# Four output map steps of a state space layer, moved from VectorE to GpSimd

## The chip, the cores and the metric

One Trainium2 chip; the kernel runs on all 8 cores, each with its own share of the sequence. The metric is the device time of one execution, that of the slowest core, in microseconds.

## What is computed

One encoder layer on x (1, 2048, 1024), float32. The parts that matter here:

```python
h = rms_norm(x, g_norm_mix) * (1 + sc1) + sh1
u, p = split(h @ w_in)                      # 512 channels each
# u: 32 groups of 16 channels, each with a complex diagonal state of 64
lam_bar = exp(lam * dt)
state_t = lam_bar * state_{t-1} + b_bar @ u_t
y_t     = Re(c_mat @ state_t) + d * u_t
# then GELU and a gated linear; pooling on p; output projection; gated MLP with a width 3 convolution; RMSNorm
```

## The kernel before, in words

Each core owns 256 positions and works with windows of the 2048 positions up to its last one. The state recurrence is written in chunks of 8 positions. The input map `it` turns the 8 inputs of a chunk into a state, the output map `cl` turns a state into the 8 outputs: slot t of `cl` (128 partitions, 32 groups x 16 channels, 9 slots) is c times the t-th power of lam_bar. One map step makes one slot with three instructions on 128x512 float32: a product of the real parts of c with table x9 into the slot (L1039), a product of the imaginary parts with table y9 into a scratch tile (L1042), and their sum into the slot (L1051).

The state at the start of a core's own positions is a sum over all earlier chunks, weighted by powers of lam_bar. These powers are made in 16 rounds of two groups: `powers_parts` (L1008) makes two products (L1017, L1020) on 128x448, `powers_sum` (L1022) their sum (L1025) into one of three buffers `t_buf`. TensorE turns each round with four transposes (`flip_powers`, L1511, L1520) into a PSUM bank, and ScalarE copies it to the tile `e` (`e_copy`, L531). A round waits on VectorE until the round three before it has been turned. In this text, turn r and power r are round r of this.

The same stretch holds the input projection. It goes over 16 tiles of 128 rows, numbered 0 to 15 (`u_tile`, L1445): for each, ScalarE makes a rounded copy x_h (L473) and the squares, VectorE the remainder x_l (`x_low`, L938), TensorE 24 matmuls (L1461, L1462, L1468) and the sums of squares (L1408), VectorE the scaled result (`u_out`, L962). The turns are placed between the matmuls of tiles 10 to 15 by the table `ROUNDS` (L297). The order on VectorE is written out by hand: the loop at L1160 makes power r, and the table `behind` (L1155) names what else is done after each of them, the four early map steps (`early_map`, L1083) among them: step 0 behind power 4, then one each behind powers 6, 7 and 8. A step makes the products of the next step ahead of its own sum, so five instructions stand behind power 4, three behind 6, three behind 7 and one behind 8.

The early steps read c from tiles `c_in0`, loaded by the SyncE queue (L412) behind the load of x tile 11, once the pooling projection is through (p_mm 4). `c_in0` lies where the second half of `e` ends, so the copy of power row 12 (`e_copy(12)`, L537) waits until the four steps are done (`cl_first`). Two steps (7 and 8 of `cl`) lend their slots as scratch. `cl` also shares space with the scratch tiles of the input map, which VectorE makes just before the powers (`in_step`, semaphore it_ready). The other readers of `cl` come much later: `response` (L1604) on TensorE and slot 8 on GpSimd (L819).

GpSimd makes constants at the start; its next work in the kernel before are the rotations (L793), behind `t_flip` 16 and `u_mm` 16, that is, behind the last power's turn and the last input tile; then slot 8 of `cl`, then the pooling sums.

Of the kernel before, what the change touches and what calls it, by code (L numbers as in the profile page):

```python
# [21 lines left out]
ALU = mybir.AluOpType  # L22
ACT = mybir.ActivationFunctionType

P = 128
# [5 lines left out]
G, H, NS = 32, 16, 64  # L31
SSM_W = G * H
KS = SSM_W // P
CH = 8
# [61 lines left out]
def ring_units(j):  # L96

    before = [unit_v(j + 1)] if 0 < j < NF - 1 else [unit_d(NF - 1)] if j == NF - 1 else []
    behind = [unit_d(j)] if j < NF - 1 else []
    last = [unit_g(j + 2)] if j < NF - 2 else []  # L100
    return before, behind, last


class Chain:
# [5 lines left out]
    def mark(self, ins):  # L110

        self.n += 1
        ins.then_inc(self.sem, 1)
        return self.n

    def need(self, n):
        self.eng.wait_ge(self.sem, n)
# [5 lines left out]
def build(nc, I):  # L123
# [5 lines left out]
    def at(name, kib, shape, dtype=F32):  # L129
        size = int(np.prod(shape[1:])) * (2 if dtype == BF16 else 4)  # L130
        assert kib * 1024 + size <= LIMIT, name
        return nc.alloc_sbuf_tensor_at(name, list(shape), dtype, offset=base + int(kib * 1024))

    def sem(name):
        return ctx.enter_context(nc.semaphore(name))
# [22 lines left out]
    x9, y9 = (at(n, 26.5 + 1.125 * i, [P, CH + 1, G]) for i, n in enumerate(("x9", "y9")))  # L158
    pt = at("pt", 28.75, [P, 4, PT])
    c_in = [at(f"c_in{i}", 33.125 + 2 * i, [P, G, H]) for i in range(2)]  # L160
    c_in0 = [at(f"c_in0{i}", 195.75 + 2 * i, [P, G, H]) for i in range(2)]
    ut = at("ut", 15, [P, G, NC])

    def col(name, i=0, n=1):
        a = COLS[name][0] + i
        return cols[:, a:a + n]
# [14 lines left out]
    cl = at("cl", 133.75, [P, G, CH + 1, H])  # L181
# [76 lines left out]
    ang_ready, sin_ready, pow_ready, w_ready, tab_ready, it_ready = (sem(n) for n in (  # L258
        "ang_ready", "sin_ready", "pow_ready", "w_ready", "tab_ready", "it_ready"))
# [18 lines left out]
    ld_c0, cl_first, cl_last, rot_ready = (sem(n) for n in ("ld_c0", "cl_first", "cl_last", "rot_ready"))  # L278
# [35 lines left out]
    CL_DVE = 4  # L314
# [455 lines left out]
    @block.gpsimd  # L770
    def _(pool):
        chain = Chain(chain_g, pool)
        L, mark, need = chain.link, chain.mark, chain.need
        TT = Q.tensor_tensor

        def line(t, value, base):

            return Q.affine_select(out=t, in_=t, compare_op=ALU.not_equal, fill=value, base=base,
                                   pattern=[[-1, t.shape[1]]], channel_multiplier=1)

        Q.memset(ones[:], 1.0).then_inc(consts, 1)
        for t in (ident, swap, fold1, fold2):
            L(Q.memset(t[:], 0.0))
        line(ident[:], 1.0, 0).then_inc(consts, 1)
        L(line(swap[:], 1.0, -NS))
        line(swap[:], -1.0, NS).then_inc(consts, 1)

        L(line(fold1[:, 0:NS], 1.0, 0))
        line(fold1[:, 0:NS], -1.0, -NS).then_inc(consts, 1)
        L(line(fold2[:, NS:P], 1.0, 0))  # L790
        line(fold2[:, NS:P], 1.0, -NS).then_inc(consts, 1)

        def rotations(lev, tmp):  # L793

            w = 1 << lev
            src, dst = slice(0, w), slice(w, 2 * w)
            cw, sw = (t[:, DOUBLE[lev], :].unsqueeze(2).to_broadcast([P, G, w]) for t in (cs, sn))
            t1, t2 = (t[:, :, 0:w] for t in tmp)
            TT(ec[:, :, dst], ec[:, :, src], cw, ALU.mult)
            TT(t1, es[:, :, src], sw, ALU.mult)  # L800
            TT(es[:, :, dst], es[:, :, src], cw, ALU.mult)
            L(TT(t2, ec[:, :, src], sw, ALU.mult))
            ends = [TT(ec[:, :, dst], ec[:, :, dst], t1, ALU.subtract), TT(es[:, :, dst], es[:, :, dst], t2, ALU.add)]
            if lev == len(DOUBLE) - 1:
                for end in ends:
                    end.then_inc(rot_ready, 1)
            else:
                L(ends[1])

        pool.wait_ge(t_flip, 16)  # L810
        pool.wait_ge(sq_row, NTILE)
        pool.wait_ge(u_mm, NTILE)
        Q.tensor_copy(ec[:, :, 0], cs[:, DOUBLE[0]])
        L(Q.tensor_copy(es[:, :, 0], sn[:, DOUBLE[0]]))
        for lev in range(len(DOUBLE)):
            rotations(lev, turn_tmp)

        pool.wait_ge(ld_c, 32)
        pool.wait_ge(cl_first, CH - CL_DVE)  # L819
        for i in range(2):  # L820
            gs = slice(i * G // 2, (i + 1) * G // 2)
            out = cl[:, gs, CH, :]
            L(TT(out, c_in[0][:, gs], x9[:, CH, gs].unsqueeze(2).to_broadcast([P, G // 2, H]), ALU.mult))
            L(TT(map_tmp[:], c_in[1][:, gs], y9[:, CH, gs].unsqueeze(2).to_broadcast([P, G // 2, H]), ALU.mult))
            last = TT(out, out, map_tmp[:], ALU.add)
            if i == 0:
                L(last)
        last.then_inc(cl_last, 1)

        pool.wait_ge(cl_rest, CL_DVE)  # L830
        pool.wait_ge(cl_last, 1)
        pool.wait_ge(pt_ready, 1)
        pool.wait_ge(u_ev, NTILE)
        for w, win in enumerate(WINDOWS):
            if w == 2:
                pool.wait_ge(x_ready, 2)
            cur, sh, n = pt[:, w], 1, 0
            while sh < win:
                nxt, lo = pl[n % 2], 2 * sh - 1
                L(TT(nxt[:, lo:], cur[:, lo:], cur[:, lo - sh:PT - sh], ALU.add))  # L840
                cur, sh, n = nxt[:], sh * 2, n + 1
            edge = slice(PW, PW + max(WINDOWS))
            L(TT(cur[:, edge], cur[:, edge], col("inv_count", w * max(WINDOWS), max(WINDOWS)), ALU.mult))
            L(Q.tensor_scalar(cur[:, PW - HALO:PW], cur[:, PW - HALO:PW], 1.0 / win, None, ALU.mult))
            L(Q.tensor_scalar(cur[:, edge.stop:], cur[:, edge.stop:], 1.0 / win, None, ALU.mult))
            last = TT(pt[:, w, PW - HALO:], cur[:, PW - HALO:], pt[:, w, PW - HALO:], ALU.subtract)
            if w + 1 < len(WINDOWS):
                L(last)
        last.then_inc(pooled, 1)

    @block.vector
    def _(dve):
        chain = Chain(chain_v, dve)
        L, mark, need = chain.link, chain.mark, chain.need
        TT, TS, STT = V.tensor_tensor, V.tensor_scalar, V.scalar_tensor_tensor
# [177 lines left out]
        def map_steps(out, a, x, y, taus, tmp, ready):  # L1033

            parts = {}

            def products(i):
                t = taus[i]
                TT(out[:, :, t, :], a[0][:], x(t).unsqueeze(2).to_broadcast([P, G, H]), ALU.mult)  # L1039
                if i >= 2:  # L1040
                    dve.wait_ge(ready, i - 1)
                parts[i] = mark(TT(tmp[i % 2], a[1][:], y(t).unsqueeze(2).to_broadcast([P, G, H]), ALU.mult))  # L1042

            def step(i):
                if i == 0:
                    products(0)
                if i + 1 < len(taus):
                    products(i + 1)
                need(parts[i])
                t = taus[i]  # L1050
                TT(out[:, :, t, :], out[:, :, t, :], tmp[i % 2], ALU.add).then_inc(ready, 1)  # L1051

            return step
# [24 lines left out]
            TT(wim[:, 1:8], wim[:, 1:8], tb_, ALU.add).then_inc(w_ready, 1)  # L1078

        in_step = map_steps(it, b_in, lambda t: x8[:, CH - 1 - t], lambda t: y8[:, CH - 1 - t], range(CH), [t[:] for t in it_tmp], it_ready)  # L1080
        early_step = map_steps(cl, c_in0, lambda t: x9[:, t], lambda t: y9[:, t], range(CH - CL_DVE), [cl[:, :, t, :] for t in (7, 8)], cl_first)

        def early_map(i):  # L1083
            dve.wait_ge(ld_c0, 32)
            early_step(i)

        def diagonal():

# [62 lines left out]
        def pool_edge():  # L1151
            dve.wait_ge(p_ev, 4)
            TT(pt[:, :, 0:PW], pt[:, :, 0:PW], col("tok_valid", 0, PW).unsqueeze(1).to_broadcast([P, 4, PW]), ALU.mult).then_inc(pt_ready, 1)

        behind = {1: [(x_low, 11)], 3: [(x_low, 12)], 4: [(early_map, 0)], 5: [(window_start, 8, 12)],  # L1155
                  6: [(window_end, 8, 12, 4), (u_out, 8), (x_low, 13), (early_map, 1)],
                  7: [(u_out, 9), (early_map, 2)], 8: [(u_out, 10), (early_map, 3)], 9: [(x_low, 14), (u_out, 11)], 11: [(window_start, 12, 14)],
                  12: [(window_end, 12, 14, 5), (x_low, 15), (u_out, 12)], 13: [(u_out, 13)]}
        parts = powers_parts(0)
        for r in range(16):  # L1160
# [16 lines left out]
        for r in range(8):  # L1177
            dve.wait_ge(ld_its[r // 4], 32)
            dve.wait_ge(st_mm, r + 1)
            for g in range(4 * r, 4 * r + 4):  # L1180
                src = ps[r % 4][:, g % 4 * P:(g % 4 + 1) * P]
                STT(us[:, 0, g, :], src, 1.0, it[:, g].rearrange("p t h -> p (t h)"), ALU.mult, ALU.mult, accum_out=red[:, 0, g:g + 1])
                last = STT(its[:, g], src, 1.0, its[:, g], ALU.mult, ALU.mult, accum_out=red[:, 1, g:g + 1])
# [120 lines left out]
        for j in range(NF):  # L1304
            c, g, v = cv[j % 2][:], ps[j % 2], ps[2 + j % 2]
            a, t = ga[j % 2], ties[j % 2]
            before, behind, last = ring_units(j)
# [547 lines left out]
```

## Time and profile before

| | |
|---|---|
| median of 3 runs | 513.81 us (513.58 to 514.3) |
| profiled execution | 512.81 us |
| its span, slowest core (core 3) | 511.3 us |
| spans of the 8 cores | 505.5 to 511.3 us |
| granted TensorE clock of core 3, share of full speed | 0.960 |
| busy: TensorE, VectorE, ScalarE, GpSimd | 459.8, 370.2, 235.2, 42.2 us |

The span runs from the first to the last instruction of the slowest core; 1.5 us of the execution's time lie around it. PE is TensorE's matmul part, PEld its weight load, DVE VectorE, ACT ScalarE, POOL GpSimd, SP SyncE. Times of a row count from the span's start. The end of a matmul is modelled and overlaps the next one's start, and instructions of VectorE overlap by some 0.1 us as well, so the pace is read from start to start.

### The profile page before, as it was taken

How to read it: one execution, taken by the hardware profiler on the slowest of the kernel's cores; microseconds unless marked ns; L12 is line 12 of the kernel's file. 1: busy time of each engine (PE TensorE's matmuls, PEld its weight loads, DVE VectorE, ACT ScalarE, POOL GpSimd, SP SyncE). 2: the span in 40 equal slices, each digit the busy share in tenths (PEclk: the TensorE clock that was granted, in tenths of full speed). 3: DMA queues.
4: the chain of work that ended last, by engine and by line, in shares of the span. 5: the costliest groups of instructions: out<-in, count | busy, mean ns of one | idle time of the engine just before them, and what ended most of it. 6: DMA issues, size and time to landing. Idle time of an engine off the chain costs nothing.

```text
span 511.3 us, 10582 instructions; the slowest of 8 cores (505.5 to 511.3 us)
## 1 busy us (share of the span) xinstructions
PE 459.8 (90%) x3510; PEld 394.3 (77%) x3510; DVE 370.2 (72%) x782; ACT 235.2 (46%) x453; POOL 42.2 (8%) x80
## 2 busy tenths in 40 slices
PE   4599987999697998789879999999999999999993
PEld 0166654778574887549758799999999999999993
DVE  4898236879899969475533558889898977787863
ACT  1362372852253533415433456555454555555443
POOL 2000000000000078407100000000000000000000
PEclk9989998999899998989897999999999999999996
DMA  7998513142211293659998441778687565555302
GB/s 223 306 328 258 184 52 114 42 125 47 78 42 42 46 199 96 219 97 305 332 331 311 149 141 46 248 246 264 229 265 245 157 222 165 192 163 203 125 1 84
DMA packets 28870, 88.52 MB, mean 173 GB/s; under 512 B 6864, under 2 KB 8016, under 8 KB 28304
## 3 DMA queue, kind: packets, MB, share of 16 engines
q1 hardware_dynamic: 26160, 86.72, 54.1%
q10 hardware_dynamic: 2656, 1.12, 0.9%
q8 instruction: 29, 0.48, 0.4%
q14 instruction: 25, 0.20, 0.2%
HBM read 83.50 MB, written 1.05 MB: 165 GB/s over the span
## 4 chain that ended last, share of the span: by engine, by line
PE 64%; DVE 18%; issue 7%; ACT 5%; DMA 4%; DVEq 1%; SPq 0%; ACTq 0%
PE bank L1758 12%; PE bank L1355 9%; PE bank L1357 9%; PE bank L1356 9%; PE bank L1461 4%; DMA w_raw<-units 3%; PE bank L1462 3%; PE bank L1468 3%; PE bank L1365 2%; PE bank L1557 2%; PE bank L1586 1%; PE bank L1590 1%; PE bank L1408 1%; PE bank L1520 1%; ACT w_h L529 1%
## 5 line engine op out<-in xcount | busy, mean ns | idle before, releaser
L1031 DVE TENSOR_TENSOR w_l<-w_raw,w_h 128x1024 fp32r<-128x1024 f32 x82 | 100.8, 1231 | 21.4 <-ACT w_h L529 21.1
L1355 PE MATMUL bank<-h_h,w_h 128*128 128x260 f32 (+1 forms) x352 | 99.7, 283 | 0.3 <-DVE h_l L1280 0.3
L1357 PE MATMUL bank<-h_h,w_l 128*128 128x260 f32 (+1 forms) x352 | 99.5, 283 | 0.0
L529 ACT CAST w_h<-w_raw 128x1024 fp32r<-128x1024 f32 x82 | 86.1, 1052 | 28.2 <-PE bank L1357 16.8
L1356 PE MATMUL bank<-h_l,w_h 128*128 128x260 f32 (+1 forms) x352 | 98.8, 281 | 0.0
L1355 PEld LDWEIGHTS bank<-h_h,w_h 128*128 128x128 f32 x352 | 66.3, 188 | 0.7 <-issue 0.6
L1356 PEld LDWEIGHTS bank<-h_l,w_h 128*128 128x128 f32 x352 | 66.3, 188 | 0.0
L1357 PEld LDWEIGHTS bank<-h_h,w_l 128*128 128x128 f32 x352 | 66.1, 188 | 0.0
L1461 PE MATMUL bank<-wu_h,x_h 128*128 128x512 f32 x120 | 52.2, 435 | 2.8 <-DVE u L966 2.8
L1758 PE MATMUL bank<-hid_h,w_h 128*128 128x256 f32 x176 | 49.9, 283 | 1.6 <-DVE hid_l L1330 1.6
L1758 PE MATMUL bank<-hid_h,w_l 128*128 128x256 f32 x176 | 49.8, 283 | 0.0
L1758 PE MATMUL bank<-hid_l,w_h 128*128 128x256 f32 x176 | 49.8, 283 | 0.0
L1462 PE MATMUL bank<-wu_l,x_h 128*128 128x512 f32 x120 | 47.5, 396 | 0.0
L1758 PEld LDWEIGHTS bank<-hid_h,w_h 128*128 128x128 f32 x176 | 33.7, 192 | 2.0 <-issue 2.0
L1758 PEld LDWEIGHTS bank<-hid_h,w_l 128*128 128x128 f32 x176 | 33.7, 191 | 0.0
L1758 PEld LDWEIGHTS bank<-hid_l,w_h 128*128 128x128 f32 x176 | 33.7, 191 | 0.0
L1468 PE MATMUL bank<-wu_h,x_l 128*128 128x512 f32 x120 | 32.9, 412 | 0.0
L1461 PEld LDWEIGHTS bank<-wu_h,x_h 128*128 128x128 f32 x120 | 22.7, 189 | 12.5 <-issue 9.3
L747 ACT ACTIVATE silu<-conv 128x256 f32<-128x256 f32 x22 | 9.2, 420 | 44.3 <-DVE conv L1317 44.3
L1468 PEld LDWEIGHTS bank<-wu_h,x_l 128*128 128x128 f32 x120 | 23.0, 197 | 5.5 <-issue 0.8
L1462 PEld LDWEIGHTS bank<-wu_l,x_h 128*128 128x128 f32 x120 | 22.8, 190 | 3.5 <-issue 0.2
L940 DVE TENSOR_TENSOR x_l<-x_raw,x_h 128x1024 fp32r<-128x1024 f32 x16 | 19.5, 1222 | 5.8 <-ACT x_h L473 5.2
(324 smaller groups left out, 909.0 us busy)
## 6 DMA issues: line engine op xcount, KB each, us to landing
w_raw<-units SPq DMA_DIRECT2D x82, 512.0 KB, 4.7
mod_raw<-w_adr SPq DMA_DIRECT2D x24, 512.0 KB, 11.9
ada<-w_adr SPq DMA_DIRECT2D x16, 512.0 KB, 10.8
x_raw<-xu SPq DMA_DIRECT2D x16, 512.0 KB, 6.6
mod_raw<-w_ada SPq DMA_DIRECT2D x8, 512.0 KB, 5.4
x_own<-xo SPq DMA_DIRECT2D x2, 1120.0 KB, 12.8
wu_raw<-wu SPq DMA_DIRECT2D x4, 512.0 KB, 17.8
it_swapped<-it SPq DMA_DIRECT2D x4, 512.0 KB, 9.7
```

The source lines that it names most:

```text
L529: A.copy(wh[u % NH][:], raw[u % NR][:]).then_inc(ring_hi, 1)
L940: TT(xl[n % 2][:], xraw[n % 2][:], xh[n % 2][:].bitcast(F32), ALU.subtract).then_inc(x_lo, 1)
L1031: TT(wl[u % NH][:], raw[u % NR][:], wh[u % NH][:].bitcast(F32), ALU.subtract).then_inc(ring_lo, 1)
L1355: T.matmul(out, sh, mh, start=first, stop=False)
L1356: T.matmul(out, sh, ml, start=False, stop=False)
L1357: return T.matmul(out, sl, mh, start=False, stop=last)
L1365: last = T.matmul(ps[PART_BANK[i]][32 * q:32 * (q + 1), :], csc[:, k:k + 1].to_broadcast([P, 32]), t[:, 512 * h:512 * (h + 1)], start=k < ...
L1461: T.matmul(o, xh[n % 2][:, k], wuh[:, k], start=k == 0, stop=False)
L1462: T.matmul(o, xh[n % 2][:, k], wul[:, k], start=False, stop=False)
L1468: last = T.matmul(o, xl[n % 2][:, k], wuh[:, k], start=False, stop=k == KD - 1)
L1557: last = T.matmul(ps[r % 4][:, g % 4 * P:(g % 4 + 1) * P], ee[:, h, g, :], us[:, h, g, :], start=h == 0, stop=h == 1)
L1758: last = T.matmul(o, s[u % NH][:, ks], m[j % 2][:], start=j == 0 and k % 2 == 0 and n == 0, stop=j == NF - 1 and n == 2, skip_group_check= ...
```

## The change

The four early steps leave VectorE and its table `behind`, and GpSimd makes them, ahead of its rotations. It waits for the tables, for the input map (whose scratch tiles lie in `cl`) and for `c_in0`. The scratch tile alternates between slots 7 and 8 as before. Within a step, GpSimd waits for the second product before the sum (`L` marks an instruction and waits for it), and for the sum before the next step. Whoever waited for `cl_first` waits for the same count as before.

```diff
@@ on GpSimd, between the constants and the rotations
+        pool.wait_ge(tab_ready, 2)
+        pool.wait_ge(it_ready, CH)
+        pool.wait_ge(ld_c0, 32)
+        for t in range(CH - CL_DVE):
+            out, tmp = cl[:, :, t, :], cl[:, :, 7 + t % 2, :]
+            TT(out, c_in0[0][:], x9[:, t].unsqueeze(2).to_broadcast([P, G, H]), ALU.mult)
+            L(TT(tmp, c_in0[1][:], y9[:, t].unsqueeze(2).to_broadcast([P, G, H]), ALU.mult))
+            last = TT(out, out, tmp, ALU.add)
+            last.then_inc(cl_first, 1)
+            pool.wait_ge(cl_first, t + 1)
+
         pool.wait_ge(t_flip, 16)
@@ on VectorE
-        early_step = map_steps(cl, c_in0, lambda t: x9[:, t], lambda t: y9[:, t], range(CH - CL_DVE), [cl[:, :, t, :] for t in (7, 8)], cl_first)
-
-        def early_map(i):
-            dve.wait_ge(ld_c0, 32)
-            early_step(i)
...
-        behind = {1: [(x_low, 11)], 3: [(x_low, 12)], 4: [(early_map, 0)], 5: [(window_start, 8, 12)],
-                  6: [(window_end, 8, 12, 4), (u_out, 8), (x_low, 13), (early_map, 1)],
-                  7: [(u_out, 9), (early_map, 2)], 8: [(u_out, 10), (early_map, 3)], 9: [(x_low, 14), (u_out, 11)], 11: [(window_start, 12, 14)],
+        behind = {1: [(x_low, 11)], 3: [(x_low, 12)], 5: [(window_start, 8, 12)],
+                  6: [(window_end, 8, 12, 4), (u_out, 8), (x_low, 13)],
+                  7: [(u_out, 9)], 8: [(u_out, 10)], 9: [(x_low, 14), (u_out, 11)], 11: [(window_start, 12, 14)],
```

## Rows read from the trace of the kernel before

**Rows 1.** The page: busy time, share of the span and instructions of each engine.

```profile
PE 459.8 (90%) x3510; PEld 394.3 (77%) x3510; DVE 370.2 (72%) x782; ACT 235.2 (46%) x453; POOL 42.2 (8%) x80
```

**Rows 2.** Busy time by stretch: length, engines, granted clock, DMA share, GB/s.

```profile
128.00:143.50 15.50, 11.32 (x63) 8.89 (x64) 12.55 (x24) 4.79 (x10) 0.00 (x0) 0.89 0.19 64
143.50:164.00 20.50, 16.77 (x112) 12.42 (x111) 19.91 (x39) 9.57 (x21) 0.00 (x0) 1.00 0.14 51
```

**Rows 3.** Waits from 128 to 164.2 us: us in total, times, longest.

```profile
PE bank L1520 <- DVE t_buf L1025: 7.8, 4, 4.3
...
DVE x_l L940 <- ACT x_h L473: 1.7, 1, 1.7
...
DVE t_buf L1017 <- PE bank L1520: 0.9, 2, 0.6
```

**Rows 4.** Timeline of VectorE: start, us, line, operation [idle before]; powers, first map step.

```profile
129.16 0.63 DVE L1017 TENSOR_TENSOR t_buf<-tbase,lc 128x448 f32<-128x448 f32 x1
...
131.31 0.62 DVE L1025 TENSOR_TENSOR t_buf<-t_buf,t_tmp 128x448 f32<-128x448 f32 x1
...
137.85 0.62 DVE L1025 TENSOR_TENSOR t_buf<-t_buf,t_tmp 128x448 f32<-128x448 f32 x1
...
143.52 0.69 DVE L1039 TENSOR_TENSOR cl<-c_in,x 128x512 f32<-128x512 f32 x1
```

**Rows 5.** Timeline of TensorE: first turn and what follows; starts of tiles 11 to 15.

```profile
132.18 0.65 PE L1520 MATMUL bank<-ident,t_buf 128*128 128x128 f32 x4 [4.32 <-DVE t_buf L1025]
132.57 3.66 PE L1468 MATMUL bank<-wu_h,x_l 128*128 128x512 f32 x8
...
136.42 0.47 PE L1461 MATMUL bank<-wu_h,x_h 128*128 128x512 f32 x1
...
141.56 2.09 PE L1468 MATMUL bank<-wu_h,x_l 128*128 128x512 f32 x8
...
143.84 0.47 PE L1461 MATMUL bank<-wu_h,x_h 128*128 128x512 f32 x1
...
164.13 0.48 PE L1461 MATMUL bank<-wu_h,x_h 128*128 128x512 f32 x1
...
171.99 0.47 PE L1461 MATMUL bank<-wu_h,x_h 128*128 128x512 f32 x1
```

**Rows 6.** Timeline of VectorE from 192 to 206 us, beside GpSimd's work of [rows 8].

```profile
192.88 0.29 DVE L1182 SCALAR_TENSOR_TENSOR u<-bank,it 128x128 f32<-128x128 f32 x1
...
201.24 1.10 DVE L1042 TENSOR_TENSOR c_map_tmp<-c_in,y 128x512 f32<-128x512 f32 x1
202.27 1.10 DVE L1039 TENSOR_TENSOR cl<-c_in,x 128x512 f32<-128x512 f32 x1
203.30 1.21 DVE L1042 TENSOR_TENSOR c_map_tmp<-c_in,y 128x512 f32<-128x512 f32 x1
204.43 0.68 DVE L1051 TENSOR_TENSOR cl<-cl,c_map_tmp 128x512 f32<-128x512 f32 x1
205.03 0.68 DVE L1039 TENSOR_TENSOR cl<-c_in,x 128x512 f32<-128x512 f32 x1
```

**Rows 7.** SyncE's queue and the DMA issues from 123.2 us: c_in, KB each, landing.

```profile
123.27 1.08 SPq L412 DMA_DIRECT2D c_in<-ssm  x2
...
c_in<-ssm SPq DMA_DIRECT2D x2, 256.0 KB, 5.2
```

**Rows 8.** Timeline of GpSimd: rotations on 256 and 512 columns, a late map step.

```profile
188.77 0.63 POOL L801 TENSOR_TENSOR s_sin<-s_sin,cs 128x256 f32<-128x256 f32 x1
...
190.13 0.73 POOL L803 TENSOR_TENSOR s_cos<-s_cos,turn_tmp 128x256 f32<-128x256 f32 x1
...
191.69 1.06 POOL L799 TENSOR_TENSOR s_cos<-s_cos,cs 128x512 f32<-128x512 f32 x1
...
195.93 1.28 POOL L803 TENSOR_TENSOR s_cos<-s_cos,turn_tmp 128x512 f32<-128x512 f32 x1
...
202.97 0.99 POOL L825 TENSOR_TENSOR cl<-cl,map_tmp 128x256 f32<-128x256 f32 x1
```

## The prediction

> **What bounds the kernel now.** I read the page first. TensorE is busy 90% of the span [rows 1], so at first sight work on VectorE should be free. That share is an average over stages, and the edit lies in one of them, so I cut that stage out. From 128 to 164 us TensorE is busy only 11.3 of 15.5 us and 16.8 of 20.5 us, while VectorE is busy 12.6 and 19.9 us and GpSimd not at all [rows 2]. Here VectorE makes the sixteen power rows (L1017, L1020, L1025), TensorE turns each round of two groups (L1520) between the matmuls of an input tile, and ScalarE copies the turned rows out. The waits say who holds whom: four times TensorE sat idle before a turn until VectorE had written the powers, 7.8 us in all, 4.3 of it in one piece; in the other direction VectorE waited 1.7 us for ScalarE's x_h and 0.9 us for a turn [rows 3]. So VectorE bounds this stage, with 2.6 us of slack in it, all of it before 142 us.
>
> Where inside the stage does it bind? The first of the 12 instructions of the four map steps starts at 143.52 us [rows 4], the last lies behind power 8. TensorE's first matmul of input tile 12 starts at 143.84, that of tile 14 at 164.13, that of tile 15 at 171.99 [rows 5]. Tile 14 took 7.86 us and waited for nobody. Two such tiles would be 15.7 us; tiles 12 and 13 took 20.3. So TensorE lost 4.6 us to VectorE while the map steps were in the way, and this is all that their removal can give back. From tile 14 on TensorE is the bound.
>
> **What is removed.** VectorE starts such an instruction 0.60 us after the one before (204.43 to 205.03 in [rows 6]); 12 x 0.60 = 7.2 us leave its stream: five of them behind power 4, three behind power 6, three behind power 7, one behind power 8.
>
> **What is added, and when.** GpSimd gets the same 12 instructions on 128x512 and one wait per step. It waits for the input map (VectorE, done before the first power at 129.16 [rows 4]) and for the two loads of c_in. Those are issued from 123.27 us on and land 5.2 us after issue [rows 7], the second at about 129.2. So GpSimd starts at about 129.2, 14 us before VectorE's first step of before, on top of the first powers, the very place where TensorE waits longest. No DMA moves and none is added; the SyncE queue is the same. The waits on GpSimd hold up nothing: its next work, the rotations, needs the last input tile, which starts at 171.99 [rows 5].
>
> **What an instruction costs on GpSimd.** A 128x512 product takes 1.06 us and a sum 1.28 us; on 128x256 these are 0.63 and 0.73 [rows 8]. VectorE was busy then too, but with instructions of another kind (one input in PSUM, one in SBUF, first line of [rows 6]); I call these the lone durations. Eight products and four sums are 13.6 us; if one of VectorE's instructions of some 0.5 us comes before each, 20 us: done by about 150 us. The next reader of these steps is the copy of power row 12 on ScalarE, behind its turn in tile 14, after 164 us. So I cost GpSimd's own slowness at nothing: 14 us of other work cover it.
>
> **What it costs VectorE.** This is the main term. In this trace the two engines meet with such work only from 201 to 204 us, and there they take turns. VectorE's map instructions start at 201.24, 202.27, 203.30 and 204.43, that is 1.03, 1.03 and 1.13 us apart, then 0.60 again once GpSimd has ended [rows 6]; GpSimd's last 128x256 sum meanwhile takes 0.99 us and not 0.73 [rows 8]. So one GpSimd product of 256 columns delays VectorE by 1.03 - 0.60 = 0.43 us and one sum by 0.53. For 512 columns I add what the lone duration grows by: 1.06 - 0.63 = 0.43 and 1.28 - 0.73 = 0.55. A product then delays VectorE by 0.86 us and a sum by 1.08. VectorE's powers and low halves are all of the colliding kind (two inputs in SBUF) and come without a gap, so each of the 12 instructions meets one: 8 x 0.86 + 4 x 1.08 = 11.2 us. Bounds: if the delay grows only in proportion to the lone durations (1.06/0.63 and 1.28/0.73), it is 0.72 and 0.93, in all 9.5 us; if the lone duration is lost whole, 8 x 1.06 + 4 x 1.28 = 13.6 us. I take 11.2, since the measured delay lies 0.2 us under the lone duration at 256 columns and that part looks fixed.
>
> **The walk.** VectorE alternates with GpSimd from the first power. Four instructions of GpSimd (0.86 + 0.86 + 1.08 + 0.86) come before the sum of power 0, so that it ends at 135.6 and not at 131.9 [rows 4], and TensorE's first turn comes at about 135.8 instead of 132.18 [rows 5]. All 12 are through before the sum of power 3; its end moves from 138.5 to about 149.3 (11.2 less some 0.3 us of waiting that vanishes there). In the kernel before, tile 12 started 5.3 us after that sum, at TensorE's own pace; now the turn ahead of it waits for the sum, and with 0.6 us for the handover and the turn itself tile 12 starts at about 149.9 instead of 143.84, 6.1 us late. From there VectorE catches up: the 1.7 us wait for x_h and the rest of the 0.9 vanish, and 7.2 us of map steps are gone. I allow 0.2 for one new wait, of power 7 for turn 4. At power 9 VectorE is late by 11.2 - 2.6 - 7.2 + 0.2 = 1.6 us. TensorE says the same from its side: 6.1 late at tile 12, less the 4.6 us of waits that end, is 1.5. After tile 13 nothing in the stage has slack to give it back: TensorE runs on to the state sums behind tile 15, the swapped loads are issued when the last tiles are through, and everything behind is chained to these. So the end moves by 1.6 us.
>
> The profiled execution took 512.81 us, 1.0 under the median of the runs, 513.81. I put the difference on the median: 513.81 + 1.6 = **515.4 us**.
>
> **The rivals.**
> *Faster: the engines don't block each other.* The place is the first four powers, the price is 11.2 us of delay. Without it the removal gives back all 4.6 us that TensorE lost in tiles 12 and 13: 513.81 - 4.6 = 509.2. The break-even is at 2.6 + 7.2 - 0.2 = 9.6 us, 0.80 us of delay per GpSimd instruction; my 11.2 is 0.93. For it: the lone durations of [rows 8] were taken beside a busy VectorE. Against it: that work of VectorE reads PSUM and one SBUF tile; the powers read two SBUF tiles, as the map steps of [rows 6] do, and those were delayed. Chance 0.10.
> *No change that can be measured.* A measurement of this kernel can tell 0.2%, about 1.0 us. At the lower bound of 9.5 us the sum is 9.5 - 9.6 = -0.1: 513.7. Chance 0.20.
> *Whole instructions are lost.* With 13.6 us the sum is 13.6 - 9.6 = +4.0: 517.8. The rows at 256 columns speak against it (0.43 lost of 0.63). Chance 0.12. The Trainium skill, page "SBUF — State Buffer", section "Who interferes with whom", speaks for this case and against the whole change: of a VectorE instruction with two SBUF inputs and a GpSimd instruction that reads SBUF, the one that starts second blocks until the first has ended. That they take turns, as it implies, the trace shows; that the whole duration is lost, it doesn't.
> *The clock.* In the kernel before, the eight matmuls after the 4.3 us wait took 3.66 us where eight later ones took 2.09 [rows 5]; the granted clock of that stretch is 0.89, the next one's 1.00 [rows 2]. The wait now lasts nearly 8 us, and a second, short one follows before tile 11. If the first 16 matmuls of tile 11 ran at the lower of the two levels (1.2 GHz, not 2.4) as well, each taking 0.2 us more, that tile would last 7.4 (136.42 to 143.84) + 3.2 us from about 140.6 on, and tile 12 would start at 151.2 and not at 149.9: 1.3 us more, +2.9, 516.7. Chance 0.13.
> My forecast has the remaining 0.45.
>
> **The numbers.** From 513.0 (just under the lower bound) to 518.0 (whole instructions lost): this leaves out the faster rival and little else. Faster by over 0.2%: 0.10. Within 0.2%: 0.22, the no-change case and the low edge of the forecast. Slower: 0.68, the rest.
>
> **What would show it.** In the changed profile GpSimd's 12 instructions should start near 129 us and end near 150, most of them longer than 1.06 or 1.28 us; VectorE's first powers should start about 1.4 us apart and not 0.54; TensorE's wait before the first turn should grow from 4.3 to about 8 us; tile 12 should start about 6 us later, tile 14 about 1.6, with no wait left in tile 13. I am wrong if VectorE's powers keep their 0.54 us pitch beside GpSimd, if the copy of power row 12 waits for GpSimd, or if the lateness at 164 us is gone by the end.

## The result and the profile after

The changed kernel took 515.17 us (median of 20 runs, 513.25 to 516.44), the kernel before 513.03 in the runs beside it (20 runs, 511.73 to 516.05). The ratio is 1.0032, 95% interval 1.0018 to 1.0046: slower by 1.6 us, between 0.9 and 2.4 (the two medians alone lie 2.1 apart). In a profiled execution where some cores show a lower granted clock than the others, those cores are left out below.

The page's first part: VectorE has 12 instructions fewer, and is busier (370.2 us in [rows 1]); GpSimd has 12 more.

```profile
PE 460.6 (90%) x3510; PEld 396.2 (77%) x3510; DVE 375.5 (73%) x770; ACT 234.7 (46%) x453; POOL 60.2 (12%) x92
```

The two stretches of [rows 2], on the slowest core of the changed kernel (core 6; the first power starts at 130.91 there and at 129.16 in [rows 4], so 1.75 us of any comparison of clock times is the later start):

```profile
128.00:143.50 15.50, 7.46 (x29) 5.68 (x29) 15.10 (x16) 3.04 (x7) 11.74 (x9) 0.78 0.19 63
143.50:164.00 20.50, 18.91 (x134) 14.12 (x133) 19.64 (x33) 10.78 (x23) 5.70 (x4) 1.00 0.25 78
```

In the first, VectorE is busy throughout and has issued 16 instructions rather than 24, while TensorE falls from 11.32 to 7.46 us. In the second TensorE is nearly full (18.91 rather than 16.77): what it lost at the start it partly makes up there.

VectorE's timeline at the powers, and at the small instructions that meet GpSimd further on:

```profile
130.91 0.63 DVE L1028 TENSOR_TENSOR t_buf<-tbase,lc 128x448 f32<-128x448 f32 x1
131.45 1.48 DVE L1031 TENSOR_TENSOR t_tmp<-tbase,ls 128x448 f32<-128x448 f32 x1
132.85 1.47 DVE L1028 TENSOR_TENSOR t_buf<-tbase,lc 128x448 f32<-128x448 f32 x1
134.25 1.68 DVE L1031 TENSOR_TENSOR t_tmp<-tbase,ls 128x448 f32<-128x448 f32 x1
135.85 1.47 DVE L1036 TENSOR_TENSOR t_buf<-t_buf,t_tmp 128x448 f32<-128x448 f32 x1
...
143.67 1.34 DVE L1159 TENSOR_TENSOR pt<-pt,cols 128x96 f32<-128x96 f32 x1
...
150.42 0.61 DVE L1036 TENSOR_TENSOR t_buf<-t_buf,t_tmp 128x448 f32<-128x448 f32 x1
...
156.02 0.63 DVE L1028 TENSOR_TENSOR t_buf<-tbase,lc 128x448 f32<-128x448 f32 x1 [0.27 <-PE bank L1526]
```

GpSimd's timeline, its first three instructions and the last of the 12:

```profile
131.04 1.40 POOL L815 TENSOR_TENSOR cl<-c_in,x 128x512 f32<-128x512 f32 x1 [126.22 <-DMA c_in<-ssm]
132.41 1.43 POOL L816 TENSOR_TENSOR cl<-c_in,y 128x512 f32<-128x512 f32 x1
133.99 1.46 POOL L817 TENSOR_TENSOR cl<-cl 128x512 f32<-128x512 f32 x1
...
148.01 1.48 POOL L817 TENSOR_TENSOR cl<-cl 128x512 f32<-128x512 f32 x1
```

Read the two side by side: one instruction of VectorE, one of GpSimd, and so on, nearly without exception from 131 to 149.5. VectorE's starts are 1.40 us apart across a product (131.45 to 132.85, 132.85 to 134.25) and 1.60 across a sum (134.25 to 135.85), against 0.54 alone. When GpSimd has ended, the power at 150.42 is back at 0.61. The size of VectorE's own work does not matter: 128x96 elements took 1.34 us, where they took 0.25 in the kernel before.

TensorE's timeline in tiles 11 and 12, the first matmul of tile 14, and the first state sum:

```profile
137.58 1.09 PE L1526 MATMUL bank<-ident,t_buf 128*128 128x128 f32 x4 [7.96 <-DVE t_buf L1036]
138.32 3.51 PE L1474 MATMUL bank<-wu_h,x_l 128*128 128x512 f32 x8
...
142.82 0.40 PE L1467 MATMUL bank<-wu_h,x_h 128*128 128x512 f32 x1
...
148.60 0.63 PE L1526 MATMUL bank<-ident,t_buf 128*128 128x128 f32 x4 [1.39 <-DVE t_buf L1036]
148.99 2.10 PE L1474 MATMUL bank<-wu_h,x_l 128*128 128x512 f32 x8
151.29 0.63 PE L1526 MATMUL bank<-ident,t_buf 128*128 128x128 f32 x4 [0.20 <-DVE t_buf L1036]
151.68 0.47 PE L1467 MATMUL bank<-wu_h,x_h 128*128 128x512 f32 x1
...
167.53 0.47 PE L1467 MATMUL bank<-wu_h,x_h 128*128 128x512 f32 x1
...
185.02 1.24 PE L1563 MATMUL bank<-u,e 128*128 128x128 f32 x9 [1.51 <-DVE u L977]
```

The first state sum in the kernel before (core 3):

```profile
181.35 13.86 PE L1557 MATMUL bank<-u,e 128*128 128x128 f32 x122 [1.25 <-DVE u L966]
```

The wait before the first turn is 7.96 us (4.32 in [rows 5]), a second of 1.39 follows, and after 0.20 at 151.29 none is left until tile 14: three waits from 128 to 166 us, 9.6 us in all by the view of waits, where [rows 3] had four with 7.8, three of them (3.5 us) after the start of tile 12, in tile 13. Counted from the first power row, tile 12 starts at 20.77 (14.68 before), tile 14 at 36.62 (34.97), the first state sum at 54.11 (52.19): 6.09, 1.65 and 1.92 us late. This sets core 6 against core 3; in the medians over the eight cores of each kernel it is 6.3, 1.85 and 2.1.

For all that follows I use one measure, the **stage**: from the start of the first power row to the start of the first state-sum matmul, worked out from these two timelines on each core of a profiled execution. Before it is 52.0 to 53.3 us over the eight cores, median 52.2; after, 54.1 to 54.5, median 54.3. It doesn't see when the stage starts, which differs by 2 to 4 us from core to core in either kernel. What is left of the span after the first power grew too, in the median of the cores from 379.7 to 382.0 us: the lateness is not given back.

### The profile page after: what moved, and what is told of

It is laid out like the page before. It is cut to its first block, busy times and chain, and to the rows that moved or that the text cites. A ratio compares the mean times of both kernels' runs of the same rounds, so it can differ in the third digit from the quotient of the medians.

```text
span 512.7 us, 10583 instructions; the slowest of 8 cores (509.8 to 512.7 us)
## 1 busy us (share of the span) xinstructions
PE 460.6 (90%) x3510; PEld 396.2 (77%) x3510; DVE 375.5 (73%) x770; ACT 234.7 (46%) x453; POOL 60.2 (12%) x92
## 4 chain that ended last, share of the span: by engine, by line
PE 65%; DVE 16%; issue 7%; ACT 5%; DMA 5%; SPq 1%; DVEq 1%; ACTq 0%
PE bank L1764 12%; PE bank L1361 9%; PE bank L1363 9%; PE bank L1362 9%; DMA w_raw<-units 4%; PE bank L1467 3%; PE bank L1474 3%; PE bank L1563 3%; PE bank L1468 3%; PE bank L1371 1%; DVE t_tmp L1031 1%; PE bank L1592 1%; PE bank L1596 1%; PE bank L1414 1%; DVE t_buf L1036 1%
## 5 line engine op out<-in xcount | busy, mean ns | idle before, releaser
L951 DVE TENSOR_TENSOR x_l<-x_raw,x_h 128x1024 fp32r<-128x1024 f32 x16 | 20.4, 1275 | 5.2 <-ACT x_h L473 4.5
```

The costliest lines, as they stand in the source:

```text
L951: TT(xl[n % 2][:], xraw[n % 2][:], xh[n % 2][:].bitcast(F32), ALU.subtract).then_inc(x_lo, 1)
```

## The experiments

"From after" and "from before" say which kernel was edited. Ratios are to runs of the kernel before made beside them, with the 95% interval.

| run | what differs | ratio | stage, median us |
|---|---|---|---|
| before | | 1 | 52.23 |
| changed kernel | | 1.0032 [1.0018, 1.0046] | 54.34 |
| e1 | GpSimd's 12 instructions are fills | 0.9898 [0.9867, 0.9930] | 48.24 |
| e2 | GpSimd's 12 instructions are copies | 0.9940 [0.9903, 0.9976] | 50.84 |
| e3 | GpSimd starts after power 3 | 1.0093 [1.0059, 1.0127] | 56.55 |
| e11 | e3, TensorE kept at work before turn 6 | 1.0066 [1.0045, 1.0088] | 55.86 |
| e4 | GpSimd two steps, VectorE two | 1.0054 [1.0012, 1.0095] | 55.00 |
| e9 | GpSimd two steps, VectorE two, later | 1.0011 [0.9990, 1.0031] | 51.77 |
| e6 | after, 20 extra matmuls before turn 0 | 1.0030 [1.0009, 1.0052] | 54.49 |
| e10 | after, 32 extra matmuls before turn 0 | 1.0040 [1.0024, 1.0056] | 54.18 |
| e7 | before, 16 extra matmuls before turn 0 | 0.9952 [0.9928, 0.9976] | 50.64 |
| e5 | before, VectorE makes two steps later | 0.9959 [0.9934, 0.9983] | 49.04 |
| e8 | e5 and e7 together | 0.9903 [0.9874, 0.9933] | 47.02 |

### The price of one GpSimd instruction: e1 and e2

From after; e1 keeps GpSimd's 12 instructions, waits and sizes, but they read nothing:

```diff
-            TT(out, c_in0[0][:], x9[:, t]...)
-            L(TT(tmp, c_in0[1][:], y9[:, t]...))
-            last = TT(out, out, tmp, ALU.add)
+            Q.memset(out, 0.0)
+            L(Q.memset(tmp, 0.0))
+            last = Q.memset(out, 0.0)
```

> Leaves out the four map steps: GpSimd fills the same places with 12 fills of a constant on 128x512, which read nothing from SBUF, behind the same waits. Theory (GpSimd's reads of SBUF and VectorE's instructions with two SBUF inputs take turns, 0.86 us of delay per product and 1.07 per sum): a fill delays nobody, VectorE's powers keep their 0.54 us pitch, and the removal shows alone: 4.6 us faster than the kernel before (4.0 to 5.0). Rival (any GpSimd instruction beside VectorE's holds it up, or the loss comes from the new waits and the order): powers stay over 1 us apart or the gain stays under 2 us.

Measured: 5.2 us faster than before (3.6 to 6.8), the stage 4.0 us shorter. Timelines of GpSimd and VectorE in e1 (core 6):

```profile
127.69 0.52 POOL L815 MEMSET cl<- 128x512 f32 x1 [122.86 <-DMA c_in<-ssm]
...
129.44 0.52 POOL L815 MEMSET cl<- 128x512 f32 x1
```

```profile
128.21 0.63 DVE L1028 TENSOR_TENSOR t_buf<-tbase,lc 128x448 f32<-128x448 f32 x1
128.75 0.62 DVE L1031 TENSOR_TENSOR t_tmp<-tbase,ls 128x448 f32<-128x448 f32 x1
129.28 0.62 DVE L1028 TENSOR_TENSOR t_buf<-tbase,lc 128x448 f32<-128x448 f32 x1
```

The power at 129.28 has a fill beside it and is as long as one alone. So neither GpSimd's presence, nor its writes, nor its waits delay VectorE: without a delay, taking the map steps off VectorE is worth about what the prediction gave for that case (4.6).

e2 reads one tile instead of two:

```diff
+            Q.tensor_copy(out, c_in0[0][:])
+            L(Q.tensor_copy(tmp, c_in0[1][:]))
+            last = Q.tensor_copy(out, tmp)
```

> Leaves out the four map steps: 12 copies of 128x512 on GpSimd, one SBUF input each instead of two. Theory: a copy reads half as much, so it delays VectorE by about half, 0.43 to 0.5 us each, 5 to 6 us in all, less than the 7.2 us removed plus the slack: 2 to 3.5 us faster than before. Rival (it is the write that collides, or the whole instruction is lost whatever it reads): the pitch of the powers stays near 1.4 us and the time near that of the changed kernel.

Measured: 3.1 us faster (1.2 to 5.0), the stage 1.4 shorter. The timelines of GpSimd, then of VectorE, in e2 (core 6):

```profile
128.37 0.61 POOL L815 COPY cl<-c_in 128x512 f32<-128x512 f32 x1 [123.55 <-DVE it L1062]
...
131.05 0.82 POOL L815 COPY cl<-c_in 128x512 f32<-128x512 f32 x1
131.82 1.00 POOL L816 COPY cl<-c_in 128x512 f32<-128x512 f32 x1
```

```profile
128.88 0.63 DVE L1028 TENSOR_TENSOR t_buf<-tbase,lc 128x448 f32<-128x448 f32 x1
129.42 1.03 DVE L1031 TENSOR_TENSOR t_tmp<-tbase,ls 128x448 f32<-128x448 f32 x1
130.38 1.02 DVE L1028 TENSOR_TENSOR t_buf<-tbase,lc 128x448 f32<-128x448 f32 x1
131.32 1.02 DVE L1031 TENSOR_TENSOR t_tmp<-tbase,ls 128x448 f32<-128x448 f32 x1
```

They alternate here too, but a copy costs 0.95 - 0.54 = 0.41 us, and one that meets nothing takes 0.61. Over the four kinds the delay of VectorE is 0 for a fill, 0.41 for a copy, 0.86 for a product and 1.06 to 1.08 for a sum, where the instruction alone takes 0.52, 0.61, 1.06 and 1.28. For those that read SBUF the delay is the lone duration less 0.2 us, the same 0.2 as at 256 columns. The total time follows: -5.2, -3.1, +1.6 us.

### Is it the place? e3 and e11

From after; GpSimd's loop starts once power 3 is written, where TensorE has its longest wait behind it:

```diff
         pool.wait_ge(ld_c0, 32)
+        pool.wait_ge(t_ready, 4)
         for t in range(CH - CL_DVE):
```

> The changed kernel, but GpSimd also waits for power 3 before its steps, so that the delay does not fall on the first turns. Theory (what counts is the sum of the delays up to power 9): the first turn comes as in the kernel before, the delay falls on powers 4 to 8 instead, the sum is the same 11.2 us less 7.2 removed less some 2.2 of slack: 1 to 2.5 us slower than before. Rival (the loss comes from the place: the long wait of TensorE before turn 0 and its clock after it): with the first turns in place, no slower than before, 0 to 3 us faster.

Measured: 4.8 us slower than before (3.0 to 6.5), the stage 4.3 longer: more than expected, and for a reason I had not written. The first turns were on time (3.0 us after the first power, as before), so a "place" theory by which the harm lies in the first turns fails. TensorE in tiles 12 and 13 of e3 (core 6), then the stretch by windows:

```profile
156.57 1.02 PE L1527 MATMUL bank<-ident,t_buf 128*128 128x128 f32 x4 [4.03 <-DVE t_buf L1037]
...
158.26 0.77 PE L1468 MATMUL bank<-wu_h,x_h 128*128 128x512 f32 x1 [0.67 <-DVE u L978]
...
164.24 0.60 PE L1527 MATMUL bank<-ident,t_buf 128*128 128x128 f32 x4
```

```profile
157.00:165.00 8.00, 7.33 (x37) 5.01 (x36) 6.63 (x12) 3.17 (x7) 0.00 (x0) 0.59 0.22 68
```

The wait has moved from turn 0 to turn 6. After it comes tile 13, at a granted clock of 0.59 over this window, that is for the most part at 1.2 GHz, and it takes 7.7 us from turn 6 to turn 7 where the changed kernel takes 4.1. In shorter windows the clock is at the lower level for 6.8 us here, from 156.6 to 163.4; in the kernel before, after the wait of 4.32 us before turn 0, it was for 3.4, from 132.6 to 136.0. Why it stays down longer here is not shown; a second wait, of 0.67 us, falls into it. One line more, of VectorE's timeline: a statistics instruction with one input, 0.16 us alone, also waited for GpSimd. It is so on all eight cores, and on each it ends within 0.05 us of GpSimd's sum.

```profile
150.42 1.24 DVE L894 TENSOR_SCALAR stat<-sum_row 128x4 f32<-128x4 f32 x1
```

e11 is e3 with TensorE given work in that wait:

```diff
+            if r == 6:
+                pe.wait_ge(e_ev, 6)
+                for i in range(14):
+                    T.matmul(ps[7][:], wuh[:, i % KD, 0:P], wuh[:, i % KD], ...)
```

> The kernel whose GpSimd steps wait for power 3, with 14 extra matmuls ahead of turn 6, where TensorE waited 4.0 us and then ran tile 13 at the lower clock (0.59 granted). Theory (of the 4.4 us that it lost in this stage some 2.3 are the clock in tile 13, the rest is VectorE's delay): 1.5 to 3 us slower than before. Rival (VectorE's delay is larger there than assumed and the clock costs nothing): 4 to 5 us slower, as without the extra matmuls.

Measured: 3.4 us slower than before, a little outside what was expected. Tile 13 now takes 4.0 us, at a granted clock of 1.00, so the lower clock, with the 0.67 us wait in it, is what stretched it. But the fill came late and ran at the lower clock itself, as TensorE's timeline in e11 (core 6) shows: it waited for ScalarE to free the bank, its 14 matmuls took 5.04 us, and turn 6 came some 3 us later than in e3 (1.6 on two cores).

```profile
154.86 5.04 PE L1522 MATMUL bank<-wu_h 128*128 128x512 f32 x14 [2.35 <-ACT e L539]
159.74 0.60 PE L1531 MATMUL bank<-ident,t_buf 128*128 128x128 f32 x4
163.73 0.60 PE L1531 MATMUL bank<-ident,t_buf 128*128 128x128 f32 x4
```

How much of e3's excess is the clock's alone is therefore not settled: e11 gave back 1.4 us of the 4.8 by the two ratios, whose intervals overlap.

### Fewer steps on GpSimd: e4 and e9

e4, from after: GpSimd makes steps 0 and 1, VectorE steps 2 and 3 behind powers 6 and 7.

```diff
-        for t in range(CH - CL_DVE):
+        for t in range(2):
...
+        early_step = map_steps(cl, c_in0, ..., range(2, 4), ...)
...
-                  6: [(window_end, 8, 12, 4), (u_out, 8), (x_low, 13)],
-                  7: [(u_out, 9)], ...
+                  6: [(window_end, 8, 12, 4), (u_out, 8), (x_low, 13), (early_map, 0)],
+                  7: [(u_out, 9), (early_map, 1)], ...
```

> GpSimd makes only steps 0 and 1, VectorE steps 2 and 3 behind powers 6 and 7. Theory: 5.6 us of delay, 3.6 us removed, and the slack of 2.6 us taken up for the most part: between 0.5 faster and 0.5 slower than before. Rivals: the loss is in proportion to the steps, 0.8 us slower; or it is a fixed cost of waking GpSimd there, 1.6 us slower as with four.

Measured: 2.8 us slower than before (0.6 to 4.9), the stage 52.8 to 56.4. This expectation missed. By the prediction's sum half the delay, 5.6 us, against half the removal, 3.6, and 2.6 of slack should leave about nothing. VectorE's timeline in e4 (core 7) shows where the slack went:

```profile
142.64 1.23 DVE L951 TENSOR_TENSOR x_l<-x_raw,x_h 128x1024 fp32r<-128x1024 f32 x1 [1.08 <-ACT x_h L473]
...
144.43 0.63 DVE L1028 TENSOR_TENSOR t_buf<-tbase,lc 128x448 f32<-128x448 f32 x1 [0.56 <-PE bank L1532]
...
146.73 0.63 DVE L1028 TENSOR_TENSOR t_buf<-tbase,lc 128x448 f32<-128x448 f32 x1 [0.60 <-PE bank L1532]
...
150.71 0.63 DVE L1028 TENSOR_TENSOR t_buf<-tbase,lc 128x448 f32<-128x448 f32 x1 [1.12 <-PE bank L1532]
```

VectorE still waits 3.4 us, for x_h and for turns. GpSimd is through early, TensorE's first turn is late by 4.1 us on this core (0.9 to 4.5 over the cores), and ScalarE's x_h and the turns behind it are late with it: turn 6 still by 4.2. The waits are not slack: they move along with what they wait for. With four steps the delay outlasts them, because VectorE stays behind until power 3: on no core of the changed kernel does VectorE wait for x_h or for a turn between the first power and power 7.

Nor did half the removal give half the gain. Of the six instructions left to VectorE five now stand behind power 6, where three stood, and turn 7 waits longer than before (0.86 us there), as TensorE's timeline shows:

```profile
160.22 0.63 PE L1532 MATMUL bank<-ident,t_buf 128*128 128x128 f32 x4 [2.07 <-DVE t_buf L1036]
```

In all, TensorE's waits in tile 13 fall only from 3.5 to 2.9 us on this core (2.1 to 3.0 over the cores). So e4 tests the halved sum together with another place for what is left; both terms, slack and removal, came out smaller than the sum has them.

e9 is e4 with steps 2 and 3 behind the last VectorE work ahead of the swapped map (the edit of e5, below).

> GpSimd makes steps 0 and 1 among the first powers as in the run with two steps, but VectorE makes steps 2 and 3 in its wait for the swapped map, as in the run that moved them there, so that no step is left in VectorE's stream of tiles 12 and 13. Theory, formed after the run with two steps came out slower than expected (a delay ahead of the first turn passes on to every later tile whole, up to 4.1 us; only the waits in tiles 12 and 13, 4.6 us, give anything back, and they end only if the removed instructions lay there): the first turns late by 2 to 4 us, tile 13 without a wait, 0.2 to 2 us faster than before. Rival (two steps on GpSimd cost 3 us whatever else is done): tile 13 keeps a wait, and the time is 0 us to 3 us slower than before less what the moved steps gain, at best equal to the run with the moved steps, 2 us faster.

Measured: no change (0.5 us faster to 1.6 slower in 513), so the expectation of a gain missed, though the stage is 0.5 shorter in the median. Its cores differ: 50.2 to 53.3, with turn 0 from 4.7 to 7.1 us after the first power, later the earlier GpSimd started against the first power. No wait of TensorE is left in tile 13. The slowest core decides the time.

### Is it the clock? e6, e10 and e7

In e6 and e10, from after, TensorE gets 20 or 32 matmuls of 128x512 into a spare bank to do in the wait before turn 0; e7 does so from before, with 16:

```diff
+            if r == 0:
+                pe.wait_ge(p_ev, 4)
+                for i in range(20):
+                    T.matmul(ps[7][:], xh[0][:, i % KD], wuh[:, i % KD], ...)
```

> The changed kernel with 20 extra matmuls on 128x512 into a free bank ahead of the first turn, where TensorE waits 8 us, so that its clock does not fall there. Theory (VectorE's delayed powers set every turn up to 3): no change against the changed kernel, 1.0 to 2.3 us slower than before. Rival (the lower clock after the longer wait is part of the loss): back to the time of before or faster.

e6 took the changed kernel's time, but it decides nothing: TensorE still waited 3.99 us behind the 20, and the eight matmuls after the turn still took 3.36. Hence e10:

> As the run with 20 extra matmuls ahead of the first turn of the changed kernel, but with 32 of them, since after 20 TensorE still waited 4 us and its clock fell all the same. With 32 the eight matmuls behind turn 0 should take 2.1 us and not 3.5. Theory (VectorE's delayed powers set turns 1 to 3, so the clock costs nothing there): the time of the changed kernel, 1.0 to 2.3 us slower than before. Rival (the lower clock is part of the loss): 0 to 0.5 us slower than before.

TensorE's timeline in e10 (core 1):

```profile
127.27 7.42 PE L1521 MATMUL bank<-wu_h,x_h 128*128 128x512 f32 x32
...
134.97 2.10 PE L1474 MATMUL bank<-wu_h,x_l 128*128 128x512 f32 x8
...
138.88 0.63 PE L1530 MATMUL bank<-ident,t_buf 128*128 128x128 f32 x4 [1.81 <-DVE t_buf L1036]
```

The eight matmuls are at full pace (2.10), and TensorE then waits longer for the next powers. Stage 54.2, ratio 1.0040: the clock adds nothing that shows to the changed kernel, where VectorE sets the pace until tile 12.

> The kernel before with 16 extra matmuls on 128x512 into a free bank ahead of the first turn, where TensorE waits 4.3 us. If the eight matmuls behind that turn then take 2.1 us and not 3.7, turn 1 comes 1.5 us earlier, and x_h and turn 2, for which VectorE waits, as well: 1 to 2 us faster than before. Rival (VectorE's own stream leaves no room): no change.

In the kernel before, the same filler is worth 2.5 us (1.2 to 3.7); the stage is 50.64, 1.6 shorter, and alike on all cores. TensorE's timeline in e7 (core 6):

```profile
128.11 3.79 PE L1515 MATMUL bank<-wu_h,x_h 128*128 128x512 f32 x16
132.61 0.63 PE L1524 MATMUL bank<-ident,t_buf 128*128 128x128 f32 x4 [0.70 <-DVE t_buf L1025]
132.99 2.09 PE L1468 MATMUL bank<-wu_h,x_l 128*128 128x512 f32 x8
```

The 1.6 us of the stage are those eight matmuls, 2.09 rather than the 3.66 of [rows 5]. The granted clock is 1.00 through them, where the kernel before had 0.50.

### Where the steps do fit: e5 and e8

e5, from before: nothing goes to GpSimd. VectorE keeps steps 0 and 1 behind powers 4 and 6, and makes steps 2 and 3 after the diagonal, where it waited for the swapped input map (4.25 us on the slowest core before, 1.3 to 4.3 over the cores). VectorE's timeline in the kernel before (core 3):

```profile
186.54 0.29 DVE L1182 SCALAR_TENSOR_TENSOR u<-bank,it 128x128 f32<-128x128 f32 x1 [4.25 <-DMA it_swapped<-it]
```

```diff
-        early_step = map_steps(cl, c_in0, ..., range(CH - CL_DVE), ...)
+        early_step = map_steps(cl, c_in0, ..., range(2), ...)
...
         diagonal()
...
+        gap_step = map_steps(cl, c_in, ..., range(2, 4), ...)
+        for i in range(2):
+            gap_step(i)
         dve.wait_ge(it_ready, CH)
```

> The kernel before, but VectorE makes only steps 0 and 1 among the powers; steps 2 and 3 it makes from the second copy of c, behind the last input tile, where it waits 4.25 us for the swapped map. GpSimd makes none. Theory (VectorE's stream up to power 9 sets tile 14, and the wait for the load covers work that collides with nobody): six instructions of 0.60 us leave the stream and fit into the wait, 3.0 to 3.8 us faster than before. Rival (the wait for the load moves or the loads of c come late, so the steps lie on the path there): 0 to 1 us faster.

Measured: 2.1 us faster (0.9 to 3.4), the stage 3.2 shorter. The stage moved as expected; of its gain the time shows two thirds. The two steps take 4.3 us there, and on six of the eight cores the wait that was to cover them was only 1.3 to 2.5. That the rest of them lies on the path is likely, but no run shows it.

e8 is e5 with e7's 16 matmuls:

> Both edits on the kernel before: two steps in the wait for the swapped map and 16 extra matmuls ahead of the first turn. If they act in different places they add up: 4.5 to 5.5 us faster than before. If VectorE's stream bounds tile 13 alone: 3.0 to 3.8 us, as with the moved steps by themselves.

Measured: 5.0 us faster (3.4 to 6.5), the stage 47.0 to 47.1 on every core. VectorE's timeline in e8 (core 0), first map step of the two and the first step on the swapped map, which waits for no DMA any more:

```profile
175.53 0.72 DVE L1039 TENSOR_TENSOR cl<-c_in,x 128x512 f32<-128x512 f32 x1 [0.24 <-DVE d_diag L1094]
...
179.79 0.28 DVE L1187 SCALAR_TENSOR_TENSOR u<-bank,it 128x128 f32<-128x128 f32 x1
```

It beats both kernels.

## Why the prediction was right

**The bound** held: in the changed kernel VectorE sets the pace until tile 12, TensorE from there. After tile 13 nothing gave the lateness back. That 515.17 us lies so near the forecast of 515.4 is in part luck: the forecast started from 513.81, the kernel before took 513.03 in the runs beside, and the medians lie 2.1 us apart, not 1.6.

**The removal**, 4.6 us if nothing delayed VectorE, was 4.0 in the stage of e1 and 5.2 (3.6 to 6.8) in the time. In the changed kernel tiles 12 and 13 take 15.85 us rather than 20.29, so 4.4 came back there; of these, 3.5 are the waits in tile 13.

**The delay** was the main term, and its sizes held: 0.86 for a product as worked out, 1.06 to 1.08 for a sum (1.08). The fixed 0.2 us under the lone duration, taken from 256 columns, is there at 512 and for the copies of e2. e1 shows that GpSimd's reads cause it, and this kernel's traces show it for VectorE's powers, a product on 128x96 and, in e3, an instruction with one input. The Trainium skill, page "SBUF — State Buffer", section "Who interferes with whom", says that VectorE instructions with two SBUF inputs contend with GpSimd instructions that read SBUF and not with those that only write it; e1 and the changed kernel agree. That the loser blocks for the whole instruction, as that page of the Trainium skill says in its section "SBUF: two separate sides", differs from the runs by that 0.2 us: whole instructions would have given the rival's +4.0, and the upper end of the ratio is +2.4.

**The walk**, counted from the first power on core 6: sum of power 3 late by 10.82 us (10.8 forecast), first turn by 3.65 (3.7), tile 12 by 6.09 (6.1), tile 14 by 1.65 (1.5), the wait before the first turn 7.96 (nearly 8), the new wait of a power for a turn 0.27 (0.2). GpSimd was through 18.6 us after the first power (20.8). The slowest core fits best here: over the eight cores the median lateness is 4.1 us at the first turn, 6.3 at tile 12 and 1.85 at tile 14, and the new wait, allowed for with 0.2, is 0.27 to 0.96.

Three steps were loose. The first is **GpSimd's start** "at about 129.2", read from one core's landing of c_in: over the cores it lay between 0.5 us ahead of the first power and 1.3 behind. The first turn then came at 7.1 to 4.7 us instead of 6.7; turn 3 came at 20.4 to 20.7 on all of them, so the four-step total doesn't mind, but e4 and e9, where GpSimd ends early, do. The second is the term **2.6 us of slack**, subtracted as if any delay could be paid from it. It held here only because the delay lasts past all the waits it counts; in e4 they moved along, and the same arithmetic missed by about 3 us (with the removal, halved there, too large as well). The third is small: the stage ends 1.92 us late on core 6, tile 14 was 1.65 late, and between them VectorE waits 0.46 us at a reciprocal (below) where it waited 0.10 before. The sum has no term for it.

**The rivals.** No blocking: e1 is that case, and gives its time. No change: the delay of 0.93 on average lies above the break-even of 0.80, and the interval excludes 0. Whole instructions lost: too dear by 0.2 us each. The clock: it did fall, from 0.89 to 0.78 in the first stretch, but on the slowest core the lower level ended with the eight matmuls after turn 0. Those of tile 11 took 0.40 us each (the line at 142.82), as before, and the turn ahead of tile 12 still waited for VectorE; e10 says the same in the time.

## What to carry to other kernels

Work moved from VectorE to GpSimd relieves VectorE only if the two don't meet: while both read SBUF, price each GpSimd instruction at its own duration less a fifth of a microsecond on VectorE's stream (measured here on float32 of 128x256 and 128x512), and compare that with what leaves it. A wait on the bound engine is slack only if what it waits for stays where it is; test this before subtracting it. Before handing work to another engine, look for a wait of the same engine to put it under (e5), and look at what TensorE's clock does after each of TensorE's waits (e7).

## What the runs showed that I had not expected

- Matmuls whose results nobody uses shortened the kernel before by 2.5 us (e7), 1.6 of it in the stage, because the eight behind the wait then ran at 2.09 us rather than 3.66.
- Waits of TensorE of about the same length cost differently: after 4.32 us before turn 0 the clock was at its lower level for 3.4 us, after 4.03 before turn 6 in e3 for 6.8, and the tile there took 7.7 us.
- Tiny instructions pay as much as large ones: 1.34 us for 128x96 elements, 1.24 for 128x4, either 1.1 more than alone.
- A small wait of VectorE stands on all eight cores of the changed kernel and on none of the kernel before. GpSimd does not cause it, since it stands in e1 too, where nothing delays VectorE. It goes by the place in VectorE's stream: with every entry of VectorE's record counted, waits and reads of the accumulator included, it is entry 443, and three more waits of 0.46 to 0.47 us stand at 699, 1083 and 1339, on every core; the distances are multiples of 128. e4 has one such wait, at 1467, and e9 two, at 443 and 1467. The change took 22 entries out of the stream, and so a reciprocal came to stand at such a place. What happens there is not shown. VectorE's timeline (core 6):

```profile
172.33 0.17 DVE L894 RECIPROCAL stat<-stat 128x2 f32<-128x2 f32 x1 [0.46 <-DVE stat L893]
```
